# Re-ordering the blocks of a mixture-of-experts stage: two-expert blocks behind the fixed ones, one-expert blocks at the end

## The chip, the cores and the metric

The kernel runs on one core of a Trainium2 chip. The metric is device time in microseconds (us) of one execution. A core has TensorE (PE, with its weight loads shown as PEld), VectorE (DVE), ScalarE (ACT), GpSimd (POOL) and SyncE (SP), and 16 DMA engines that all its queues share.

## What is computed

Two transformer-like layers over 384 tokens of width 1024 in float32: 128 context tokens and 256 latent tokens. A layer has a modulated mixer (retention, windowed attention and neighbourhood attention), a layer norm, and a mixture of experts. The change touches the mixture alone:

```python
scores = jax.nn.sigmoid((x @ w_router).astype(jnp.float32))
# group-limited choice of TOP_K = 6 of N_EXPERTS = 64 for each token, weights scaled to 2.5
def expert_block(args):
    tok, e = args
    gu = x[tok] @ w_gu[e]                                       # 1024 -> 2 * 256
    return (jax.nn.silu(gu[:, :D_EXPERT]) * gu[:, D_EXPERT:]) @ w_down[e]   # 256 -> 1024
out = lax.map(expert_block, (buf_tok.reshape(n_blocks, MOE_BLOCK), blk_e))
routed = jnp.zeros_like(x).at[buf_tok].add(out.reshape(n_slots, dm) * buf_w[:, None].astype(x.dtype))
```

A shared expert is added for all tokens. The order in which experts are worked does not enter the result.

## The kernel before, in words

A layer's expert stage has 32 blocks of 128 rows (`plan_blocks`, lines 39 to 56). Blocks 0 to 3 are fixed: expert 0 to 3, one in each with all 128 rows. The other 60 experts are sorted by how many tokens chose them, and a block holds one of them (128 rows), two (64 rows each) or three (64, 32 and 32 rows). The kinds of blocks 4 to 31 are written out by hand: four rounds of 3, 1, 3, 2, 3, 1, 2. The ranks are drawn from three iterators, so a rank keeps its room whatever the order of the kinds: ranks 4 to 11 get 128 rows, 12 to 39 get 64, 40 to 63 get 32. `LOADS` (line 61) is the list of ranks in the order of the blocks; `BLOCK_OF` (line 62) says for the n-th load which block uses it.

A load is two transfers that SP issues: the gate-up weights (2048 KB) into one of `NG = 4` ring buffers, issued in `load_gu` on line 675, and the down weights (1024 KB) into one of `ND = 6` buffers, `load_down` on line 679. SP's order is a loop over the blocks (lines 701 to 722):

```python
for b in range(NB):
    ...
    for n in block_loads(b):
        if n >= ND:
            sp.wait_ge(y_full, BLOCK_OF[n - ND] + 1)
            load_down(n, loaded(n))
    gu_now = [n for n in range(NG, E) if BLOCK_OF[n - NG] == b]
    if gu_now:
        sp.wait_ge(gu_full, b + 1)
    for n in gu_now:
        load_gu(n, loaded(n))
```

So at step b SP first issues the down weights of block b's own loads (from load 6 on; 0 to 5 go out earlier), each after the outputs of the block that used the buffer before; then it waits for block b's gate-up matmuls and issues the gate-up weights that may take the ring places that block b leaves. Behind step 5 (`SHARED_LOAD`) it issues the shared expert's weights, 3 MB, and behind step 25 (`NORM_LOAD`) the rows for the last norm, 2 MB. In layer 0 two chunks of the next layer's input weights, 2 MB each, go out behind the loop (line 727), after the gate-ups of the blocks of loads 60 and 61.

PE's order for block b: gate-up (line 1101, needs the block's gate-up weights and its turned rows), turning the rows of block b+1 (line 1088, needs their gather), down of block b-1 (line 1125, two halves), turning block b's hidden values (line 1111), and in blocks 8, 10, ... 30 a step of the shared expert (lines 1138 to 1150). A gate-up of one, two or three experts is 8, 16 or 32 matmuls, of 128, 64 or 32 columns of weights; those of narrow weights run side by side. After a gate-up ACT and DVE make the gated hidden values (lines 1883, 1632); DVE copies each output out of PSUM (lines 1648, 1649).

POOL's queue gathers the rows of block b+2 (line 1947) when the rows of block b are turned, and scatters the outputs of block b-1 (line 1953). When all scatters have landed, SP loads the rows back (line 743) and the layer's last norm follows.

Of the kernel before, what the change touches and what calls it, by code (L numbers as in the profile page):

```python
# [39 lines left out]
def plan_blocks():  # L40

    blocks = [[(n, P)] for n in range(PRE)]
    wide, half, third = iter(range(PRE, 12)), iter(range(12, 40)), iter(range(40, E))
    for _ in range(4):
        for kind in (3, 1, 3, 2, 3, 1, 2):
            if kind == 1:
                blocks.append([(next(wide), P)])  # L50
            elif kind == 2:
                blocks.append([(next(half), 64), (next(half), 64)])
            else:
                blocks.append([(next(half), 64), (next(third), 32), (next(third), 32)])
    assert all(next(left, None) is None for left in (wide, half, third))
    return blocks


BLOCKS = plan_blocks()
NB = len(BLOCKS)  # L60
LOADS = [r for b in BLOCKS for r, rows in b]
# [1984 lines left out]
```

## Time and profile before

| | us |
|---|---|
| median of 3 runs | 1951.68 |
| lowest, highest of these | 1951.29, 1959.57 |
| profiled execution | 1957.99 |
| its span, first to last instruction | 1956.3 |
| PE busy | 1591.3 (81%) |
| DVE busy | 556.6 (28%) |
| ACT busy | 319.6 (16%) |
| POOL busy | 199.0 (10%) |

The mean granted clock of TensorE in the profiled execution was 0.883 of full speed. HBM was read for 565.10 MB and written for 40.39 MB. The expert stage of layer 0 has its first gate-up at 384 us and its last output at 947 us of the span; in layer 1 these are 1342 and 1900 us.

How to read the rows: times are from the span's start. A row of a timeline has the start, the duration, the engine, the line and operation, output and inputs, shapes, and how many instructions are merged; in square brackets stands how long the engine was idle before it and what ended that. "SPq" is SP's sequencer issuing a transfer. A DMA share is the mean busy share of the 16 DMA engines.

### The profile page before, as it was taken

How to read it: one execution, taken by the hardware profiler on the slowest of the kernel's cores; microseconds unless marked ns; L12 is line 12 of the kernel's file. 1: busy time of each engine (PE TensorE's matmuls, PEld its weight loads, DVE VectorE, ACT ScalarE, POOL GpSimd, SP SyncE). 2: the span in 40 equal slices, each digit the busy share in tenths (PEclk: the TensorE clock that was granted, in tenths of full speed). 3: DMA queues.
4: the chain of work that ended last, by engine and by line, in shares of the span. 5: the costliest groups of instructions: out<-in, count | busy, mean ns of one | idle time of the engine just before them, and what ended most of it. 6: DMA issues, size and time to landing. Idle time of an engine off the chain costs nothing. (4 is left out here: it accounts for less than half of the span.)

```text
span 1956.3 us, 20299 instructions
## 1 busy us (share of the span) xinstructions
PE 1591.3 (81%) x7755; PEld 806.4 (41%) x7755; DVE 556.6 (28%) x1120; ACT 319.6 (16%) x626; POOL 199.0 (10%) x196
## 2 busy tenths in 40 slices
PE   3999989886787876868669999999859868788584
PEld 1785654642232322323248756655313323233222
DVE  1434524621011111112373434155201111111125
ACT  1322540210000000000122324211100000000000
POOL 0000000141010110110001000004200111111000
PEclk8998999798898988988789979788979888899897
DMA  8534527469999999999834443454899999999965
GB/s 340 170 129 140 189 90 303 174 259 393 415 414 418 397 405 400 414 387 407 323 115 123 140 175 103 157 225 141 316 417 408 415 406 389 422 397 388 422 245 221
DMA packets 114688, 576.86 MB, mean 295 GB/s; under 512 B 41662, under 2 KB 44238, under 8 KB 73500
## 3 DMA queue, kind: packets, MB, share of 16 engines
q1 hardware_dynamic: 94012, 534.36, 68.7%
q0 software_dynamic: 20512, 41.09, 5.6%
q8 instruction: 64, 1.05, 0.2%
q14 instruction: 36, 0.29, 0.0%
q10 hardware_dynamic: 64, 0.07, 0.0%
HBM read 565.10 MB, written 40.39 MB: 310 GB/s over the span
## 5 line engine op out<-in xcount | busy, mean ns | idle before, releaser
L1101 PE MATMUL bank<-ring,arena_a 128*32 128x512 f32 (+2 forms) x2432 | 514.5, 690 | 223.2 <-DMA ring<-in_w_expert_gu 222.1
L1101 PEld LDWEIGHTS bank<-ring,arena_a 128*32 128x32 f32 (+2 forms) x2432 | 174.0, 144 | 531.5 <-issue 530.7
L1632 DVE SCALAR_TENSOR_TENSOR arena_a<-arena_a,slot_w,bank 128x256 f32<-128x256 f32 x64 | 30.8, 481 | 648.7 <-ACT arena_a L1883 643.6
L1125 PE MATMUL bank<-arena_b,arena_a 128*32 128x512 f32 (+2 forms) x800 | 205.1, 598 | 3.0 <-DVE arena_a L1641 3.0
L1883 ACT ACTIVATE arena_a<-bank 128x256 f32<-128x256 f32 x64 | 24.6, 384 | 903.9 <-PE bank L1101 903.9
L1953 POOL DMA_INDIRECT scratch_y<-arena_a,slot_idx x64 | 65.9, 1030 | 913.1 <-DVE arena_a L1649 911.9
L869 PE MATMUL bank<-win_hi,xmT_hi 128*128 128x512 f32 (+1 forms) x288 | 109.6, 380 | 15.8 <-DVE arena_a L1252 11.8
L1125 PE MATMUL bank<-arena_a 128*32 128x512 f32 (+2 forms) x416 | 116.2, 596 | 2.4 <-DMA arena_a<-in_w_expert_down 2.4
L1648 DVE COPY arena_a<-bank 128x512 f32<-128x512 f32 x64 | 44.3, 692 | 241.8 <-PE bank L1125 241.8
L870 PE MATMUL bank<-win_hi,xmT_lo 128*128 128x512 f32 (+1 forms) x288 | 110.1, 382 | 0.0
L871 PE MATMUL bank<-w_lo,xmT_hi 128*128 128x512 f32 (+1 forms) x288 | 109.5, 380 | 0.0
L1125 PEld LDWEIGHTS bank<-arena_b,arena_a 128*32 128x32 f32 (+2 forms) x800 | 61.3, 130 | 67.4 <-issue 63.9
L1015 PE MATMUL bank<-ring,xmT 128*128 128x512 f32 x192 | 84.6, 603 | 3.2 <-ACTq L1842 3.2
L1088 PEld LDWEIGHTS bank<-cst,arena_a 128*128 128x128 f32 x480 | 55.0, 144 | 52.4 <-issue 43.2
L1088 PE MATMUL bank<-cst,arena_a 128*128 128x128 f32 x480 | 66.7, 284 | 7.5 <-DMA arena_a<-scratch_x,slot_idx 7.5
L1947 POOL DMA_INDIRECT arena_a<-scratch_x,slot_idx x60 | 64.0, 1067 | 76.8 <-DVE slot_w L1537 52.4
L1243 DVE TENSOR_TENSOR w_lo<-ring,win_hi 128x2048 fp32r<-128x2048 f32 (+1 forms) x22 | 46.2, 2098 | 79.4 <-ACT win_hi L1748 79.4
L869 PEld LDWEIGHTS bank<-win_hi,xmT_hi 128*128 128x128 f32 x288 | 54.8, 190 | 29.0 <-issue 13.1
L812 PE MATMUL bank<-ring,condT 128*2 128x512 f32 x384 | 59.7, 738 | 8.3 <-DMA ring<-in_w_mod 8.3
L1210 PE MATMUL bank<-ring,cst 128*128 128x512 f32 x64 | 33.4, 687 | 33.8 <-DMA arena_b<-scratch_y 33.8
L870 PEld LDWEIGHTS bank<-win_hi,xmT_lo 128*128 128x128 f32 x288 | 55.2, 191 | 10.8
L871 PEld LDWEIGHTS bank<-w_lo,xmT_hi 128*128 128x128 f32 x288 | 54.8, 190 | 10.3
(285 smaller groups left out, 1744.8 us busy)
## 6 DMA issues: line engine op xcount, KB each, us to landing
ring<-in_w_expert_gu SPq DMA_DIRECT2D x128, 2048.0 KB, 14.7
arena_b<-in_w_expert_down SPq DMA_DIRECT2D x88, 1024.0 KB, 22.0
ring<-in_w_mod SPq DMA_DIRECT2D x24, 2048.0 KB, 7.7
arena_a<-in_w_expert_down SPq DMA_DIRECT2D x40, 1024.0 KB, 21.1
ring<-in_w_in SPq DMA_DIRECT2D x10, 2048.0 KB, 14.4
ring<-in_w_out SPq DMA_DIRECT2D x4, 2048.0 KB, 8.0
ring<-scratch_y SPq DMA_DIRECT2D x4, 2048.0 KB, 10.8
arena_b<-scratch_y SPq DMA_DIRECT2D x8, 1024.0 KB, 17.0
```

Of the source, the lines that this page charges most:

```text
L812: ins = pe.matmul(bank[32 * j:32 * j + 2, :], condT[:, k, :], w[:, k % 2, CH * j:CH * j + CH], start=(k == 0 and not first), stop=(k + 1 = ...
L869: pe.matmul(out, hi[:, k, :], win_hi[:, k, cols], start=(k == 0), stop=False)
L870: pe.matmul(out, lo[:, k, :], win_hi[:, k, cols], start=False, stop=False)
L871: ins = pe.matmul(out, hi[:, k, :], w_lo[s][:, k, cols], start=False, stop=(k == KD - 1))
L1015: ins = pe.matmul(bank[:, :], xmT[:, k, P * t:P * t + P], w[:, k, :], start=(k == 0), stop=(k == KD - 1))
L1088: ins = pe.transpose(psum[2 + k // 4][:, P * (k % 4):P * (k % 4) + P], rows_in[:, P * k:P * k + P], ident)
L1101: ins = pe.matmul(psum[b % 2][r:r + w, :], xT[:, k, r:r + w], ring_view(gu_slot(n))[:, k, :], start=(k == 0), stop=(k == KD - 1))
L1125: ins = pe.matmul(psum[5 + f][r:r + w, :], hT[b % 2][:, k, r:r + w], down[n % ND][:, k, CH * f:CH * f + CH], start=(k == 0), stop=(k == 1))
L1243: dve.tensor_tensor(w_lo[s][:, ks, cols], ring_view(s)[:, ks, cols], win_hi[:, ks, cols].bitcast(F32), ALU.subtract).then_inc(win_lo_ready, 1)
L1648: dve.tensor_copy(ys[b % 2][:, 0:CH], psum[5][:, :])
L1947: pool.indirect_dma_start(rows_in, None, scratch_x, bass.IndirectOffsetOnAxis(ap=slot_idx[:, 0, b:b + 1], axis=0), bounds_check=TOK - 1, o ...
L1953: pool.indirect_dma_start(scratch_y, bass.IndirectOffsetOnAxis(ap=slot_idx[:, 1, b:b + 1], axis=0), ys[b % 2], None, bounds_check=TOK * TO ...
```

## The change

The kinds are no longer one round taken four times, but four rounds written out. Blocks 4 and 5 now hold two experts each; the last two blocks hold one each. The counts stay: 8 blocks of one, 8 of two, 12 of three. Nothing else is edited, and all that reads `BLOCKS`, `LOADS` and `BLOCK_OF` follows.

```diff
     blocks = [[(n, P)] for n in range(PRE)]
     wide, half, third = iter(range(PRE, 12)), iter(range(12, 40)), iter(range(40, E))
-    for _ in range(4):
-        for kind in (3, 1, 3, 2, 3, 1, 2):
+    for kinds in ((2, 2, 3, 1, 3, 2, 3), (1, 3, 2, 3, 1, 3, 2), (3, 1, 3, 2, 3, 1, 2), (3, 1, 3, 2, 3, 1, 1)):
+        for kind in kinds:
             if kind == 1:
                 blocks.append([(next(wide), P)])
             elif kind == 2:
```

Numbers of loads that the blocks have used, by block:

| block | 3 | 4 | 5 | 6 | 7 | 8 | 9 | 10 | 12 | 14 | 16 | 18 | 22 | 25 | 28 | 29 | 30 | 31 |
|---|---|---|---|---|---|---|---|---|---|---|---|---|---|---|---|---|---|---|
| before | 4 | 7 | 8 | 11 | 13 | 16 | 17 | 19 | 23 | 28 | 32 | 37 | 46 | 52 | 58 | 61 | 62 | 64 |
| after | 4 | 6 | 8 | 11 | 12 | 15 | 17 | 20 | 24 | 29 | 33 | 38 | 47 | 53 | 59 | 62 | 63 | 64 |

(Loads are numbered from 0, so "61" means that loads 0 to 60 are used.)

## Rows read from the trace of the kernel before

**Rows 1.** The page's 40 slices of the span: DMA busy tenths and GB/s.

```profile
DMA  8534527469999999999834443454899999999965
GB/s 340 170 129 140 189 90 303 174 259 393 415 414 418 397 405 400 414 387 407 323 115 123 140 175 103 157 225 141 316 417 408 415 406 389 422 397 388 422 245 221
```

**Rows 2.** Busy time by stretches: us, then PE, PEld, DVE, ACT, POOL, PEclk, DMA share, GB/s.

```profile
436.00:445.00 9.00, 9.00 (x73) 3.50 (x66) 1.22 (x3) 1.47 (x3) 2.02 (x2) 1.00 0.33 85
446.00:902.00 456.00, 345.20 (x1802) 131.49 (x1804) 60.12 (x112) 36.42 (x75) 50.93 (x50) 0.87 0.99 409
472.00:494.00 22.00, 4.53 (x18) 2.33 (x16) 2.10 (x4) 1.39 (x3) 2.02 (x2) 0.71 1.02 424
902.00:947.00 45.00, 42.72 (x210) 15.21 (x205) 12.55 (x19) 8.32 (x10) 3.52 (x3) 0.94 0.95 376
1398.00:1857.00 459.00, 345.33 (x1806) 132.31 (x1808) 60.12 (x112) 36.42 (x75) 50.92 (x50) 0.88 0.99 407
1857.00:1902.00 45.00, 41.32 (x210) 14.92 (x202) 13.10 (x19) 4.61 (x8) 3.60 (x4) 0.97 0.66 269
```

**Rows 3.** Who waited for whom: us in total, times, longest us.

```profile
PE bank L1101 <- DMA ring<-in_w_expert_gu: 222.1, 30, 19.4
```

**Rows 4.** Timeline of PE, blocks 4, 6 and 7 of layer 0, block 7 of layer 1.

```profile
427.92 1.97 PE L1088 MATMUL bank<-cst,arena_a 128*128 128x128 f32 x8 [4.92 <-DMA arena_a<-scratch_x,slot_idx]
...
435.23 7.07 PE L1101 MATMUL bank<-ring,arena_a 128*32 128x512 f32 x64
...
462.21 9.64 PE L1101 MATMUL bank<-ring,arena_a 128*32 128x512 f32 x64 [3.55 <-DMA ring<-in_w_expert_gu]
...
494.43 8.92 PE L1101 MATMUL bank<-ring,arena_a 128*64 128x512 f32 x32 [17.89 <-DMA ring<-in_w_expert_gu]
...
1448.96 9.52 PE L1101 MATMUL bank<-ring,arena_a 128*64 128x512 f32 x32 [19.42 <-DMA ring<-in_w_expert_gu]
```

**Rows 5.** Timeline of SP's sequencer, steps 4 to 6 of layer 0.

```profile
424.28 0.33 SPq L679 DMA_DIRECT2D arena_b<-in_w_expert_down  x1
443.08 2.54 SPq L675 DMA_DIRECT2D ring<-in_w_expert_gu  x3
...
454.60 0.34 SPq L675 DMA_DIRECT2D ring<-in_w_expert_gu  x1
...
472.62 2.54 SPq L675 DMA_DIRECT2D ring<-in_w_expert_gu  x3
```

**Rows 6.** Three of the seven stretches with lulls, columns as in rows 2.

```profile
650.00:656.00 6.00, 6.00 (x44) 2.32 (x38) 0.48 (x1) 1.47 (x3) 0.00 (x0) 1.00 0.69 253
...
828.00:837.00 9.00, 9.00 (x68) 3.23 (x62) 0.48 (x1) 1.47 (x3) 0.00 (x0) 0.93 0.59 214
...
1783.00:1790.00 7.00, 7.00 (x56) 2.69 (x50) 0.48 (x1) 1.47 (x3) 0.00 (x0) 1.00 0.71 246
```

**Rows 7.** Timeline of PE, gate-ups of blocks 29, 30, 31 and the last down.

```profile
901.82 10.00 PE L1101 MATMUL bank<-ring,arena_a 128*32 128x512 f32 x64 [3.49 <-DMA ring<-in_w_expert_gu]
...
916.63 7.03 PE L1101 MATMUL bank<-ring,arena_a 128*128 128x512 f32 x16
...
930.13 7.09 PE L1101 MATMUL bank<-ring,arena_a 128*64 128x512 f32 x32
...
942.56 3.65 PE L1125 MATMUL bank<-arena_b,arena_a 128*64 128x512 f32 x16 [1.50 <-DVE arena_a L1641]
```

**Rows 8.** Line 675, the issue of load 63 in layer 0 alone.

```profile
L675 SPq DMA_DIRECT2D ring<-in_w_expert_gu x1: 338/338/338, 913.7 to 913.7; - x1
...
DMA to landing us min/median/max: 13.1/13.1/13.1
```

**Rows 9.** Timeline of PE, gate-up of block 29 of layer 1.

```profile
1856.69 8.73 PE L1101 MATMUL bank<-ring,arena_a 128*32 128x512 f32 x64 [5.07 <-DMA ring<-in_w_expert_gu]
```

**Rows 10.** Timeline of PE, where the gate-ups of blocks 18 and 25 begin.

```profile
694.61 5.64 PE L1101 MATMUL bank<-ring,arena_a 128*32 128x512 f32 x28 [6.87 <-DMA ring<-in_w_expert_gu]
...
823.68 9.81 PE L1101 MATMUL bank<-ring,arena_a 128*32 128x512 f32 x64 [6.68 <-DMA ring<-in_w_expert_gu]
```

## The prediction

> **What bounds the kernel now.** I read the page's slices first: the DMA digits stand at 9 in two long stretches, one for each layer, and the gigabytes per second with them [rows 1]. The table by stretches gives the same for the expert stage alone: from 446 to 902 us the 16 DMA engines are busy 0.99 of the time at 409 GB/s, while PE is busy 345 of 456 us; layer 1 is the same from 1398 to 1857 us at 407 GB/s [rows 2]. The list of waits says what PE lacks there: the gate-up matmuls of line 1101 stood 222.1 us waiting for gate-up weights [rows 3]. So the stage is a stream of weights with a compute chain beside it, and four places matter: where the stream starts (slots come free one by one behind the four fixed blocks), its lulls, its end, and the compute left once the last full block has its weights.
>
> In the text, load n is the n-th expert to be loaded and block b the b-th block. A load is 2048 KB of gate-up and 1024 KB of down weights, 3.146 MB; at 409 GB/s that is 5.13 + 2.56 = 7.69 us.
>
> **The opening.** PE reaches block 4 at 435.23 us, and not through weights: it stood 4.92 us for block 4's gathered rows [rows 4]. A smaller block 4 doesn't start earlier. Its gate-up takes 7.07 us with three experts [rows 4]; one- and two-expert blocks that don't wait take 7.03 and 7.09 (the tail's rows); so the kinds cost PE the same, and re-ordering them costs PE nothing. SP refills the ring after each gate-up: three loads at 443.08 (loads 8, 9, 10), one at 454.60 (load 11), three at 472.62 [rows 5].
>
> The new order has two experts in blocks 4 and 5. Up to block 6 both orders have used loads 0 to 10, and from block 4 to 6 these things move:
> - After block 4 two gate-up loads are issued (8, 9), not three; load 10 goes out with load 11 after block 5, at 454.6. The queue has work meanwhile, so this alone leaves no hole.
> - The down weights of load 6 are issued by SP's loop when it comes to the block that uses them. Today this is block 4, and SP issues them at 424.28 [rows 5]; they then travel in a stretch that has room: 436 to 445 us shows a DMA share of 0.33 [rows 2]. With load 6 in block 5, SP first stands in its wait for block 4's gate-up and issues them behind loads 8 and 9, at about 446, when the stream is full. That puts 1.049 MB, **2.56 us**, into the full stretch.
> - Behind block 4 the queue then holds 8, 9, down 6, down 7 and 10, in place of 8, 9, 10. Block 6, which began at 462.21 as load 10 landed [rows 4], gets it 2 x 2.56 us later, at about 467.3. One half of that is down 7, which is carried later today anyway; the net is again 2.56.
> - The shared expert's weights are tied to SP's step 5 and come 1.1 us later, one more issue ahead of them; block 8 uses them some 40 us on. Costed at nothing; the stream hides it.
> - Gathers and scatters go by block number on POOL's queue, one pair for each block, as before. Down 8 to 10 wait for the outputs of blocks 2 to 4 in both orders.
>
> The bounds on the 2.56: nothing, if the full stretch had slack for it, and 5.13, if all of block 6's delay were kept. I take 2.56, by the share of 0.99.
>
> **The middle.** Through rounds 1 and 2 the two orders have used the same number of loads or are one apart, either way (after block 8 it is 15 against 16, after block 10 it is 20 against 19); from block 16 on the new order is always one ahead. Rounds 3 and 4 have the same kinds in the same block places as before, only one load later in the list. In a full stream each place is reached when its bytes are through. The lulls are all that order could win. They stand at gate-ups of three-expert blocks: seven of them, with shares of 0.59 to 0.88, lose 7.0 us in layer 0 and 4.9 in layer 1 (each stretch times one minus its share) [rows 6]; I named the blocks by counting the gate-up groups. Four follow a one- and a two-expert block (blocks 18 and 25 of both layers, 8.0 us), three follow a three- and a two-expert block (blocks 15 and 22 in layer 0, 22 in layer 1, 4.0 us). The new order no longer has one-two ahead of block 18 (2.3 us gained), but has three-two-three four times between blocks 9 and 28 (10, 14, 18, 22) instead of twice (15, 22), some 4 us lost over both layers. Near a tie; I take **0**, with minus 12 (every lull gone) and plus 5 as ends.
>
> **The tail.** This is where the change is paid. Today block 29 begins at 901.82 when its last weights, load 60, land. From there PE runs without waiting for weights: block 30 at 916.63, block 31 at 930.13, last matmuls at 946 [rows 7]. Load 63, issued at 913.7, landed 13.1 us later, at 926.8, 3.3 us ahead of use [rows 8]; layer 1 has the same shape from 1856.69 [rows 9]. The stretch from block 29's start to the last down matmul is some 44 us, set by PE, and three loads (61, 62, 63) land under it. DMA isn't the limit there: in layer 1 it falls to a share of 0.66 [rows 2].
>
> With one-one at the end, blocks 30 and 31 hold loads 62 and 63, and block 29 holds 59, 60 and 61. Block 29 can't begin before load 61. Only two loads are left under the same 44 us of PE work, since blocks of one and of two experts last 7.03 and 7.09 us. One whole load moves from under the tail to ahead of it: **7.69 us**. The next two don't wait: load 62 is issued with 61 after block 28, load 63 after block 29, where today two go out. The bounds: nothing, if block 29 today begins late for another reason (the row names the DMA), and 8.6 us, the mean per load of a whole round with its gathers in it: from block 18 at 694.61 to block 25 at 823.68 are 129.1 us for 15 loads [rows 10]. I take 7.69, since the load that moves brings no gathers with it.
>
> Of the price itself: the row shows 409 GB/s on this one core, and it sets the sum. The Trainium skill, HBM Reference, Specifications, gives an effective rate of about 358 GB/s per core, and says that a core streaming alone exceeds it; by 358 the two terms would be 11.7 us a layer and the sum 23.4. The measured rate decides.
>
> **The sum.** 7.69 + 2.56 + 0 = 10.25 us a layer, 20.5 us for two. The profiled execution took 1957.99 us for a span of 1956.3; it becomes 1978.5, a ratio of 1.0105. It lay 0.3% above the median of the runs shown, 1951.68, which becomes 1972.
>
> **The rivals.**
> 1. *The lulls close and down 6 is free.* Fewer slack places in the middle give back up to 12 us over both layers, and the opening costs nothing: 2 x 7.69 - 12 = 3.4 us, 1955 us. For it: 2.3 us of lulls do go by name. Against it: the three-two-three places double. Decides if the middle stretch gains over 5 us a layer. Chance 0.20.
> 2. *Faster: waits go and do not come back.* Block 7, a two-expert block behind a three, stood 17.89 and 19.42 us for weights that were issued only after block 6 [rows 4]. In the new order block 7 has one expert, load 11, issued before block 6: that wait is gone. If weights were late because they are issued late, and not because the engines are full, 37.3 us would go, against the 15.4 of the tail: 1951.7 - 21.9 = 1930 us. It decides if the DMA engines had holes while PE waited. Against it: from 472 to 494 us their share is full, at 424 GB/s [rows 2], so block 8 takes over the wait. Chance 0.08.
> 3. *The clock repays a part.* Block 29's gate-up took 10.00 and 8.73 us behind its wait, 7.07 without one; the granted clock was 0.94 and 0.97 in the two tails [rows 2, 4, 7, 9]. If the new order leaves it at full clock, 2.9 + 1.7 us go: 1967 us. The Trainium skill, Perfetto Trace Analysis, Matmul Optimizations, says that TensorE scales its power with utilization and wants matmuls back to back. Block 29 still waits here, so I give it 0.10; the answer stays slower.
> 4. *The change costs a full 8.6 us per moved load and 5 us more of lulls*: 1979 us. This lies in the forecast's own range.
>
> **How the numbers follow.** The forecast, with case 4, has 0.62, case 3 0.10, case 1 0.20, case 2 0.08. About 0.5% (9.8 us) is what a measurement of this kernel can tell from no change: 1942 and 1961. Faster 0.08; same 0.22 (case 1, and a little of the forecast with most lulls gone); slower 0.70. The forecast's own range is 1960 to 1982: from 20.5 less all lulls to case 4 with half of the 0.3% between executions. To hold 8 in 10 it reaches down to case 1, 1954.
>
> **What would show it.** Down 6 issued at about 446 and not 424; block 6 at about 467; block 7 without a wait and block 8 with one; a DMA share of 0.99 from 446 us to block 29; block 29 near 912 and, from there, 44 us to the last down matmul; each layer 10 us longer. Wrong if the share in the middle falls or rises by more than 0.01 (4.6 us a layer), if block 30 or 31 waits for weights, or if block 29 begins before 907 us.

## The result, and the profile after

The changed kernel takes 1966.45 us in the median of 8 runs, the kernel before 1954.37 us beside it. The ratio is 1.0058, 95% interval 1.0030 to 1.0087: slower by 11.3 us, 5.9 to 17.0 (the two medians lie 12.1 us apart). A second comparison gave 1.0052 (1.0030 to 1.0074). The direction is as forecast, the size about half of the 20.5 us. The profiled execution took 1971.45 us for a span of 1969.7.

The stretches of the changed kernel, columns as in [rows 2]:

```profile
434.00:445.00 11.00, 11.00 (x50) 4.45 (x49) 2.10 (x4) 1.47 (x3) 2.02 (x2) 1.00 0.27 70
446.00:909.50 463.50, 347.72 (x1854) 130.53 (x1852) 60.13 (x112) 36.44 (x75) 50.91 (x50) 0.86 0.99 411
472.00:494.00 22.00, 22.00 (x130) 8.52 (x122) 2.58 (x5) 2.94 (x6) 2.02 (x2) 0.95 1.01 422
909.50:954.00 44.50, 42.03 (x186) 16.61 (x186) 12.70 (x19) 8.21 (x10) 3.52 (x3) 0.95 0.78 306
1404.00:1870.00 466.00, 344.13 (x1862) 130.40 (x1861) 60.13 (x112) 36.50 (x76) 50.91 (x50) 0.87 0.99 410
1870.00:1915.00 45.00, 41.33 (x186) 16.85 (x186) 13.09 (x19) 4.60 (x8) 3.59 (x4) 0.96 0.52 204
```

The middle is as full as before, 0.99, and 7.5 us longer in layer 0 (463.5 against 456), 7 in layer 1 (466 against 459). The tail is as long as before and emptier: the DMA share falls from 0.95 to 0.78 in layer 0 and from 0.66 to 0.52 in layer 1. PE works on, and the bytes that lay under it are gone from there.

SP's queue in the opening, the counterpart of [rows 5]:

```profile
424.91 19.42 SPq L675 DMA_DIRECT2D ring<-in_w_expert_gu  x3
444.52 0.99 SPq L679 DMA_DIRECT2D arena_b<-in_w_expert_down  x2
454.59 1.44 SPq L675 DMA_DIRECT2D ring<-in_w_expert_gu  x2
```

The first row joins three issues: load 7 at 424.9 and loads 8 and 9 just before 444.3. The down weights of load 6 now go out at 444.5 and not at 424.3, together with those of load 7, and the engines have a share of 0.27 from 434 to 445 us.

PE's gate-ups, blocks 4, 6, 7 and 8 and then blocks 29, 30, 31 with the last down, beside [rows 4] and [rows 7]; the last line is block 29 of layer 1, beside [rows 9]. A matmul of the code stands as two in the trace, so a gate-up of one, two or three experts has 16, 32 or 64:

```profile
435.05 7.09 PE L1101 MATMUL bank<-ring,arena_a 128*64 128x512 f32 x32
...
468.00 10.04 PE L1101 MATMUL bank<-ring,arena_a 128*32 128x512 f32 x64 [9.19 <-DMA ring<-in_w_expert_gu]
...
482.85 7.03 PE L1101 MATMUL bank<-ring,arena_a 128*128 128x512 f32 x16
...
508.71 8.46 PE L1101 MATMUL bank<-ring,arena_a 128*32 128x512 f32 x64 [14.02 <-DMA ring<-in_w_expert_gu]
...
909.54 9.43 PE L1101 MATMUL bank<-ring,arena_a 128*32 128x512 f32 x64 [4.24 <-DMA ring<-in_w_expert_gu]
...
923.78 7.03 PE L1101 MATMUL bank<-ring,arena_a 128*128 128x512 f32 x16
...
937.19 7.03 PE L1101 MATMUL bank<-ring,arena_a 128*128 128x512 f32 x16
...
949.36 3.70 PE L1125 MATMUL bank<-arena_b,arena_a 128*128 128x512 f32 x8 [1.49 <-DVE arena_a L1641]
...
1869.97 8.77 PE L1101 MATMUL bank<-ring,arena_a 128*32 128x512 f32 x64 [4.71 <-DMA ring<-in_w_expert_gu]
```

Block 7's wait of 17.89 us is gone, and block 8 has one of 14.02. The wait moved, which is the argument that stood against rival 2.

Single executions of one kernel lie up to 25 us apart (1941.8 to 1966.5 in 35 runs of the kernel before), more than the effects here. So I read each variant in its trace as well, by distances inside the expert stage, in us, layer 0 / layer 1. "4 to 29" runs from the start of block 4's gate-up to that of block 29's; "29 to end" from there to the Silu (the activation on ACT) that follows block 31's gate-up. The last down matmul ended 8.8 to 9.0 us behind that Silu in every trace, so "sum" stands for the end of the stage.

| kernel | 4 to 29 | 29 to end | sum | ratio to before |
|---|---|---|---|---|
| before | 466.6 / 468.1 | 35.4 / 34.2 | 502.0 / 502.2 | 1 |
| before, second trace | 466.7 / 467.6 | 35.4 / 34.2 | 502.0 / 501.8 | |
| changed | 474.5 / 475.1 | 34.7 / 34.0 | 509.2 / 509.2 | 1.0058 |
| changed, second trace | 474.0 / 475.4 | 32.3 / 34.0 | 506.3 / 509.4 | 1.0052 (1.0030 to 1.0074) |
| opening alone | 469.4 / 471.7 | 35.2 / 34.2 | 504.7 / 505.9 | 1.0046 (1.0017 to 1.0075) |
| down 6 late alone | 469.0 / 470.6 | 35.4 / 34.8 | 504.4 / 505.4 | 1.0029 (1.0002 to 1.0055) |
| tail alone | 472.0 / 474.9 | 34.0 / 34.0 | 506.1 / 509.0 | 1.0054 (1.0022 to 1.0086) |
| changed, down 6 early | 470.8 / 473.0 | 34.0 / 33.9 | 504.8 / 506.9 | 1.0039 (1.0010 to 1.0068) |
| last two exchanged | 465.1 / 465.8 | 42.6 / 42.3 | 507.6 / 508.1 | 1.0097 (1.0062 to 1.0133) |
| three in the last block | 462.2 / 463.0 | 32.6 / 33.5 | 494.7 / 496.5 | 0.9928 (0.9898 to 0.9958) |
| down 7 and 8 early | 463.2 / 461.6 | 35.2 / 34.1 | 498.4 / 495.7 | 0.9961 (0.9933 to 0.9988) |
| both of these | 456.2 / 456.3 | 33.6 / 33.7 | 489.8 / 490.0 | 0.9910 (0.9883 to 0.9938) |
| changed, three last | 470.0 / 472.4 | 32.1 / 32.0 | 502.1 / 504.4 | 1.0029 (1.0001 to 1.0057) |

### The profile page after: what moved, and what is told of

It reads as the page before. It is cut to its first block and busy times, and to the rows that moved or that the text cites. A ratio compares the mean times of both kernels' runs of the same rounds, so it can differ in the third digit from the quotient of the medians.

```text
span 1969.7 us, 20299 instructions
## 1 busy us (share of the span) xinstructions
PE 1579.0 (80%) x7755; PEld 798.2 (41%) x7755; DVE 556.2 (28%) x1120; ACT 319.5 (16%) x626; POOL 200.2 (10%) x196
## 5 line engine op out<-in xcount | busy, mean ns | idle before, releaser
L1125 PE MATMUL bank<-arena_b,arena_a 128*32 128x512 f32 (+2 forms) x848 | 198.9, 599 | 3.1 <-DVE arena_a L1641 3.0
L869 PE MATMUL bank<-win_hi,xmT_hi 128*128 128x512 f32 (+1 forms) x288 | 110.2, 383 | 16.8 <-DVE arena_a L1252 11.3
L1125 PE MATMUL bank<-arena_a 128*32 128x512 f32 (+2 forms) x368 | 123.2, 595 | 0.0
L1210 PE MATMUL bank<-ring,cst 128*128 128x512 f32 x64 | 33.0, 681 | 34.7 <-DMA arena_b<-scratch_y 34.7
L812 PE MATMUL bank<-ring,condT 128*2 128x512 f32 x384 | 53.8, 672 | 8.0 <-DMA ring<-in_w_mod 8.0
L1015 PEld LDWEIGHTS bank<-ring,xmT 128*128 128x128 f32 x192 | 37.9, 198 | 54.3 <-issue 47.5
```

The costliest lines, as they stand in the source:

```text
L812: ins = pe.matmul(bank[32 * j:32 * j + 2, :], condT[:, k, :], w[:, k % 2, CH * j:CH * j + CH], start=(k == 0 and not first), stop=(k + 1 = ...
L869: pe.matmul(out, hi[:, k, :], win_hi[:, k, cols], start=(k == 0), stop=False)
L1015: ins = pe.matmul(bank[:, :], xmT[:, k, P * t:P * t + P], w[:, k, :], start=(k == 0), stop=(k == KD - 1))
L1125: ins = pe.matmul(psum[5 + f][r:r + w, :], hT[b % 2][:, k, r:r + w], down[n % ND][:, k, CH * f:CH * f + CH], start=(k == 0), stop=(k == 1))
L1210: ins = pe.matmul(psum[2 * t + f][:, :], ident, back_rows[t][k][:, CH * f:CH * f + CH], start=(k == 0), stop=(k == SUMMED - 1))
```

## The experiments

The theory, called the bytes theory in the expectations: the stage ends when the bytes ahead of the last wait for weights are through, plus the compute behind that wait. Its rivals are named with each run.

**The yardstick.** The kernel before and the changed one, once more each, unedited.

> The kernel before once more, for its trace alone: how far the distance from block 4 to block 29 varies between executions of one kernel. Bytes theory: 466 to 469 us, within 1.5 us of the first trace; if it varies by 4 us or more, the differences between the variants can't be read from single traces.

> The changed kernel once more, for a second trace and for its time beside the same runs of the kernel before. Bytes theory: block 29 again 474 to 476 us behind block 4 in both layers and 34 to 35 us from there to the end of block 31's gate-up; ratio 1.006 to 1.008.

From block 4 to 29 the two traces of a kernel differ by 0.1 to 0.5 us, well inside what was expected. "29 to end" is less steady: 34.7 and 32.3 in layer 0 of the changed kernel, where 34 to 35 was expected; the ratio too came out lower than the 1.006 to 1.008 expected.

Two traces are few, and the table holds a wider yardstick. "Last two exchanged" issues and computes the same as the kernel before until block 29 begins, and yet its block 29 came 1.6 and 2.0 us earlier (465.1 and 465.8). So a difference of less than 2 us in one layer isn't read here, and a size is good to about 2 us.

**The opening alone**, with the loads level again from block 10 on:

```diff
+    for kinds in ((2, 2, 3, 1, 3, 1, 3), (3, 1, 3, 2, 3, 1, 2), (3, 1, 3, 2, 3, 1, 2), (3, 1, 3, 2, 3, 1, 2)):
```

> Opening alone: the first round is 2, 2, 3, 1, 3, 1, 3 and the other three stay as before, so from block 10 on each block has the loads that it had. Bytes theory: only the down weights of load 6 move into the full stream, 2.56 us a layer less what smaller lulls give back; block 29 begins 0 to 3 us later counted from block 4, the time is 2 to 5 us over before (ratio about 1.002), and the stretch from block 29 to the last down stays 44 us. Rival (the opening's cost is absorbed): block 29 at the same distance from block 4, ratio 1.000. Rival (the opening is the larger cost): block 29 5 us later a layer, ratio 1.005.

Block 29 came 2.8 and 3.9 us later, the second a little more than the 0 to 3 expected, and the ratio was 1.0046 (1.0017 to 1.0075) and not 1.002. The rival without a cost is out.

**Down 6 late, and nothing else**, in the order of before:

```diff
-                    for n in block_loads(b):
-                        if n >= ND:
+                    for n in ([ND] if b == 5 else []) + block_loads(b):
+                        if n > ND or (n == ND and b == 5):
```

> The kernel before, with one thing changed: the down weights of load 6 are issued at SP's step 5, behind loads 8, 9 and 10, instead of at step 4. Bytes theory: 1.049 MB more in the full stream, block 29 begins 2.6 us later counted from block 4 in each layer, ratio 1.0026. Rival (slack in the stream takes it up): 0 to 1 us, ratio 1.000.

It cost 2.4 and 2.8 us, ratio 1.0029 (1.0002 to 1.0055). The mean is the term's 2.56; with a yardstick of 2 us that the two agree so closely is partly luck, but both layers and the ratio point the same way. No block differs, only the moment of one issue: so what the opening costs is, within that, what this megabyte costs. SP's queue of this run:

```profile
437.85 2.54 SPq L675 DMA_DIRECT2D ring<-in_w_expert_gu  x3
440.57 0.86 SPq L679 DMA_DIRECT2D arena_b<-in_w_expert_down  x2
```

**The changed kernel with down 6 early** gives it back:

```diff
+                    if b == 4:
+                        sp.wait_ge(y_full, BLOCK_OF[0] + 1)
+                        load_down(ND, loaded(ND))
                     for n in block_loads(b):
-                        if n >= ND:
+                        if n > ND:
```

> The changed kernel, with the down weights of load 6 issued at SP's step 4 ahead of the wait for block 4's gate-up, as the kernel before does. Bytes theory: block 29 begins up to 2.6 us earlier a layer than in the changed kernel (472 instead of 474.5 us behind block 4 in layer 0), ratio 1.003 to 1.006 to before, 2 to 5 us under the changed kernel. Rival (the opening costs nothing): no difference to the changed kernel, ratio 1.006 to 1.008.

3.5 and 2.3 us less than the changed kernel from block 4 to 29. The ratios (1.0039 against 1.0052 and 1.0058) point the same way, but their intervals overlap.

**The tail alone**, the opening as before; block 9 holds two experts for one, so from there on the order is one load ahead:

```diff
+    for kinds in ((3, 1, 3, 2, 3, 2, 2), (3, 1, 3, 2, 3, 1, 2), (3, 1, 3, 2, 3, 1, 2), (3, 1, 3, 2, 3, 1, 1)):
```

> Tail alone: the opening stays 3, 1, 3; block 9 holds two experts instead of one, and the last round ends with one, one. Bytes theory: block 29 begins one load later, 7.7 us a layer counted from block 4, with 44 us behind it as before; 15 us over before, ratio 1.008. If lulls also close, 6 us a layer and 1.006. Rival (the clock repays part of the tail): the 44 us shrink to 41 or 42, ratio 1.005. Rival (a last block of two waits for its weights today in most executions, so one-one gains there): ratio 1.003 or less.

Block 29 came 5.4 and 7.1 us later, a mean of 6.2, which is the expectation's case of lulls that close, and not the full 7.7; the ratio of 1.0054 was under the 1.006 that goes with it. This is the larger part of the change. The two parts don't simply add up: in layer 1 they make 3.9 + 7.1 = 11.0 us and the changed kernel only 7.4, and the ratios of the two together say 1.010 where the changed kernel has 1.0052 to 1.0058. Blocks 30 and 31 did not wait:

```profile
906.09 8.77 PE L1101 MATMUL bank<-ring,arena_a 128*32 128x512 f32 x64 [4.68 <-DMA ring<-in_w_expert_gu]
919.67 7.03 PE L1101 MATMUL bank<-ring,arena_a 128*128 128x512 f32 x16
933.07 7.03 PE L1101 MATMUL bank<-ring,arena_a 128*128 128x512 f32 x16
```

**The last two blocks exchanged**, the last round ending 3, 2, 1:

> The kernel before with only its last two blocks exchanged: ..., 3, 2, 1. Block 29 begins as before (468 us behind block 4), block 30 now needs load 62, issued behind block 29's gate-up. Bytes theory: block 30 waits 4 to 6 us, the stretch from block 29's start to the end of block 31's gate-up grows from 35 to 39 to 42 us, ratio 1.005. Rival (DMA is idle enough in the tail for it): no wait, ratio 1.000.

As expected in the trace: block 30 waits 5.33 and 5.39 us, the tail grows by 7 to 8 us (42.6 and 42.3). Block 30's second load can be issued only after block 29's gate-up, at 905.4, and its gate-up follows the wait slowly:

```profile
895.86 8.77 PE L1101 MATMUL bank<-ring,arena_a 128*32 128x512 f32 x64 [4.19 <-DMA ring<-in_w_expert_gu]
914.93 9.90 PE L1101 MATMUL bank<-ring,arena_a 128*64 128x512 f32 x32 [5.33 <-DMA ring<-in_w_expert_gu]
931.36 7.03 PE L1101 MATMUL bank<-ring,arena_a 128*128 128x512 f32 x16
```

The stage grew by 12 us over both layers, which makes 1.006; the ratio of 1.0097 is more, and 1.006 lies just below its interval (1.0062 to 1.0133). Where the rest comes from no run here shows.

**Three experts in the last block**, the last round 3, 1, 3, 2, 2, 1, 3:

```diff
+    for kinds in ((3, 1, 3, 2, 3, 1, 2), (3, 1, 3, 2, 3, 1, 2), (3, 1, 3, 2, 3, 1, 2), (3, 1, 3, 2, 2, 1, 3)):
```

> The kernel before with its last round as 3, 1, 3, 2, 2, 1, 3: the last block holds three experts. Bytes theory: the end is the landing of the last load plus the compute behind it, so the fewer PE work stands behind the last wait the better. Block 31 now waits for load 63, which lands near 925 us where today block 31 begins at 930; behind it stand 17 us of compute. End of the gate-up of block 31 counted from block 4: 498 instead of 502 us, 3 to 5 us less a layer, ratio 0.996. Rival (the load that fills the last block is issued too late, so its latency stands bare): 502 to 506 us, ratio 1.000 to 1.003.

More than expected: 7.3 and 5.5 us less in the two layers, ratio 0.9928. The last long wait is now that of block 28, for load 57, and blocks 29, 30 and 31 (loads 58 to 63, six of them) come behind it, block 31 with hardly a wait (none, and 0.9 us in layer 1):

```profile
876.04 9.53 PE L1101 MATMUL bank<-ring,arena_a 128*64 128x512 f32 x32 [15.10 <-DMA ring<-in_w_expert_gu]
892.18 7.09 PE L1101 MATMUL bank<-ring,arena_a 128*64 128x512 f32 x32
904.09 7.03 PE L1101 MATMUL bank<-ring,arena_a 128*128 128x512 f32 x16
917.59 7.07 PE L1101 MATMUL bank<-ring,arena_a 128*32 128x512 f32 x64
```

The last gate-up, without a long wait ahead of it, takes 7.07 us and not 9 or 10; my expectation had it behind a wait.

**Down 7 and 8 early**, in the order of before:

```diff
-                    for n in block_loads(b):
+                    for n in {4: [6, 7, 8], 5: [], 6: [9, 10]}.get(b, block_loads(b)):
```

> The kernel before, the order of blocks as before, with the down weights of loads 7 and 8 also issued at SP's step 4, into the stretch where the DMA engines idle ahead of block 4's refills. Bytes theory: 2 x 2.56 us leave the full stream in each layer as far as the idle stretch holds them (7.2 us in layer 0, 5.7 us in layer 1): block 29 at 462 to 464 us behind block 4 instead of 466.6 and 468.1, ratio 0.995 to 0.997. Rival (the middle is not bound by bytes alone, lulls grow as much): 466 to 468 us, ratio 1.000.

Block 29 came 3.4 us earlier in layer 0 and 6.2 in layer 1, against at most 5.1 by the bytes; ratio 0.9961. The same lever as down 6, pulled the other way.

**Both**: the last round and the issue order of the last two experiments together.

> The last block of three and the early down weights 7 and 8 together. If both terms are real and independent: end of block 31's gate-up 8 us earlier behind block 4 in each layer (494 us), ratio 0.991 to 0.993. If one of them was only moved into a lull: as the better of the two alone.

12.2 and 12.0 us less to the end of the stage, more than the 8 expected and about the sum of the two experiments (10.9 and 11.8), so the two gains add up. The ratio of 0.9910 is in the expected range: 17.6 us under the kernel before. That is less than the 24 us that the two stages lost, and where the other 6 went no run here shows. The stretch that idled is now full (block 4 begins at 428.99 here):

```profile
428.00:440.00 12.00, 12.00 (x84) 4.61 (x84) 2.10 (x4) 1.47 (x3) 2.02 (x2) 1.00 0.99 385
```

and block 31 waits 0.97 us, so bytes and compute end together:

```profile
870.02 8.61 PE L1101 MATMUL bank<-ring,arena_a 128*64 128x512 f32 x32 [14.91 <-DMA ring<-in_w_expert_gu]
885.24 7.09 PE L1101 MATMUL bank<-ring,arena_a 128*64 128x512 f32 x32
897.14 7.03 PE L1101 MATMUL bank<-ring,arena_a 128*128 128x512 f32 x16
911.69 7.07 PE L1101 MATMUL bank<-ring,arena_a 128*32 128x512 f32 x64 [0.97 <-DMA ring<-in_w_expert_gu]
```

**The changed kernel with three last**, its last round 3, 1, 3, 2, 1, 1, 3:

> The changed kernel with its last round as 3, 1, 3, 2, 1, 1, 3: opening and middle as changed, only the end turned round. Bytes theory: what costs in the change is that little weight traffic is left under the last compute, not that loads are used one place earlier, so with three experts in the last block the loss turns into a gain: end of block 31's gate-up 497 to 500 us behind block 4 (changed kernel 509.2, before 502.1), ratio 0.995 to 0.998. Rival (the changed middle or opening is what costs): still 505 us or more, ratio 1.003 or more.

A half miss. It is better than the changed kernel by 5.7 and 4.9 us (against the mean of its two traces), but reaches only 502.1 and 504.4, not 497 to 500. The loss did not turn into a gain: the ratio is 1.0029 (1.0001 to 1.0057), no better than the kernel before and next to the 1.003 that the rival said, though its 505 us or more did not come. Block 28's wait is the last one here too, but it ends later: it holds loads 57 and 58, where "three in the last block" has 56 and 57.

```profile
882.05 8.46 PE L1101 MATMUL bank<-ring,arena_a 128*64 128x512 f32 x32 [15.70 <-DMA ring<-in_w_expert_gu]
897.02 7.03 PE L1101 MATMUL bank<-ring,arena_a 128*128 128x512 f32 x16
908.72 7.03 PE L1101 MATMUL bank<-ring,arena_a 128*128 128x512 f32 x16
921.92 7.07 PE L1101 MATMUL bank<-ring,arena_a 128*32 128x512 f32 x64
```

From block 28's start to the end of block 31's gate-up are 47 us of compute, with five loads behind the wait and not six. The expectation had counted to the landing of load 63, which block 31 did not wait for. Counted from block 28 the theory gives what was measured, but that was worked out after the run, and no further run tests it.

## Why the prediction was right in its mechanism, and where its sum was off

- *The bound*: right. The middle stays at 0.99, and the length of each order follows its bytes within 3 us or so.
- *The opening, 2.56 us a layer*: right within the 2 us of the yardstick, 2.4 and 2.8 us by the run that moves this issue alone, 2.8 and 3.9 by the opening alone. Block 6 began at 468.0, 467.3 was said.
- *The tail, 7.69 us a layer*: the mechanism was right; block 29 began late, nothing behind it waited, and the tail kept its length. With the tail alone it measured 5.4 and 7.1 us, what the middle gave back included.
- *The middle, taken as 0*: this is the term that was mis-sized. The two terms make 10.25 us a layer, and block 29 began 7.6 and 7.4 us later (means of two traces), so the middle gave back 2.7 us a layer. This is a difference and not a measurement: no run changes the middle alone. Up to block 28, where more traces share an order (four of before, three of changed), the difference is 8.2 and 8.4 us, which leaves 2. The bytes are as the two terms say: counted over the DMA packets from 11 us behind block 4's start to block 29, the SP queue carried 4.2 to 4.4 MB more (174.6 against 170.3 MB in layer 0). What differs is how fast the stream ran. The engines' idle time, added up in slices of 1 us, fell from 10.0 and 9.3 us (the two traces) to 7.9 and 8.1 in layer 0, and hardly in layer 1 (10.2 and 9.4, then 9.5 and 9.6). The largest lull of [rows 6], at block 25, became this one, 3.7 us then and 1.4 now:

```profile
837.00:842.00 5.00, 5.00 (x46) 1.97 (x40) 0.48 (x1) 0.72 (x2) 0.00 (x0) 1.00 0.73 305
```

  And the rate with that idle time taken out was 418.6 to 419.3 GB/s instead of 416.6 to 417.9, some 0.4%, which is just under 2 us of 455. Why the stream runs a little faster is open. It may not be the order: with the idle time left in, "last two exchanged", whose order is that of before up to block 29, already had 410.4 and 409.4 GB/s against 407.9 to 408.7, and the changed kernel 410.2 to 411.8.
- *The sum*: the stage grew by 13.0 us over both layers (mean of the sums in the table), 20.5 were said. The whole kernel gives 11.3 and 10.2 us, which is 13.0 within the interval. What lies outside the stages was put at nothing without being looked at, and it moved: see the mixer of layer 1 below.
- *Rival 1* (lulls close, the opening is free): half true, some 5.5 us came back of the 12 it wanted, and the opening was not free. *Rival 2*: its wait went and came back, as the full share said. *Rival 3* (the clock repays in the tail): in one of four readings. In the first trace block 29's gate-up took 9.43 and 8.77 us, 0.6 us less than before in layer 0 and nothing in layer 1. In layer 0 of the second it took 7.07 us, though it waited 3.93, and "29 to end" fell to 32.3. The granted clock over it was 1.00 there and 0.73 in the first trace, from the second trace and then the first:

```profile
909.82 7.07 PE L1101 MATMUL bank<-ring,arena_a 128*32 128x512 f32 x64 [3.93 <-DMA ring<-in_w_expert_gu]
910.00:925.00 15.00, 15.00 (x98) 5.92 (x91) 3.90 (x6) 1.47 (x3) 1.39 (x1) 1.00 0.98 394
```

```profile
909.00:919.00 10.00, 9.46 (x65) 2.65 (x66) 0.00 (x0) 0.00 (x0) 0.00 (x0) 0.73 0.98 404
```

## What to carry to other kernels

In this stage, which is bound by a stream of weights, re-ordering inside the stream moved some 2 to 3 us a layer; its two ends cost and gave more. At the end, find the last block that really waits for data, and put as many bytes as possible behind it, until they land just as the compute is done: here a last block of three experts, and not of one. Count from the wait that is really the last: both expectations with three experts in the last block counted from block 31's, and it was block 28's. At the start, issue whatever already has a free buffer before the queue stands in a wait: here 1 MB issued late, into a full stream, cost 2.4 and 2.8 us, which is about its whole transfer time.

## What the runs showed beside the question

- In layer 1's mixer the same instructions take different lengths. From the end of the transposes on line 885 to the start of those on line 969 it was 42.2 us in both traces of the kernel before, 34.9 and 38.7 in the changed kernel. The granted clock is the difference, 0.76 there and 0.95 here (before, then changed):

```profile
1117.00:1159.00 42.00, 39.59 (x215) 21.36 (x216) 16.10 (x45) 6.75 (x18) 2.89 (x6) 0.76 0.29 105
```

```profile
1124.00:1158.00 34.00, 31.18 (x212) 17.26 (x212) 15.54 (x41) 6.38 (x16) 2.89 (x6) 0.95 0.35 127
```

  Of the two levels, 1.2 and 2.4 GHz, the lower one is granted in a part of this stretch, and that part differs. Over the 13 traces 42.2 occurs six times, 34.8 to 34.9 four times, and 37.6 to 38.7 three times. The order of the blocks seems to have a hand in it: all four short ones belong to orders with two one-expert blocks side by side among the last three (changed, tail alone, down 6 early, changed with three last), and all six of 42.2 to orders without. From the last Silu of layer 0 to the first gate-up of layer 1 were 395.0 and 399.1 us in the changed kernel against 405.0 and 405.7, so some 8 us may have come back here that the prediction didn't price. By what path is open.
- In layer 1 block 4 began 46 to 56 us behind block 0, though blocks 0 to 3 are the same in all kernels: in the two traces of the kernel before, 46.3 and 56.0. In the second, PE stood 10.86 us for block 4's gathered rows, and 2.58 in the first:

```profile
1392.91 1.97 PE L1088 MATMUL bank<-cst,arena_a 128*128 128x128 f32 x8 [10.86 <-DMA arena_a<-scratch_x,slot_idx]
```

  This makes 9.7 of the 10.2 us by which the spans of these two traces differ (1956.3 and 1966.5); the mixer took 42.2 us in both. What spreads the other executions, which have no trace, isn't shown. It is why a change of 0.6% needs distances inside the trace beside the medians.
